# Four picks of the V side multiplied together, one in each quarter of the TensorE array, instead of two

### Which function is being tuned?

```python
def peer(h, w_pq, sub_keys, u_tab, v_tab):              # h (B,S,D), 8 heads, top 16
    q = (h @ w_pq).reshape(B, S, PEER_HEADS, 2, PEER_QDIM // 2)
    sc = jnp.einsum('bshpd,hpnd->bshpn', q, sub_keys)
    s1, i1 = lax.top_k(sc[..., 0, :], PEER_TOPK)
    s2, i2 = lax.top_k(sc[..., 1, :], PEER_TOPK)
    ...                                                  # top 16 of the sums of pairs
    top_s, pos = lax.top_k(cand, PEER_TOPK)
    eidx = jnp.take_along_axis(cidx, pos, axis=-1)
    gate = jax.nn.softmax(top_s, axis=-1).astype(h.dtype)
    ...                                                  # for each block of 128 tokens
        a = jax.nn.gelu(jnp.einsum('bqd,bqkd->bqk', xb, u_tab[e]), approximate=False)
        return jnp.einsum('bqk,bqkd->bqd', g * a, v_tab[e])
```

### What was edited?

The picks go through `weigh` four at a time, at every fourth pick, where before they went two at a time. `weigh` itself is as it was: it waits for the V slots of all the picks it is given, then goes over the two halves of the width, and in each over the picks. The same matmuls are done, in another order; `v_used` still counts each pick. Ring sizes, gathers and all other engines' programs are as before.

```diff
@@ the TensorE program, in the loop over slots @@
                     if k == 2 and 0 <= i < TURNS:
                         turn_coef(i)
-                    if g >= 0 and p % 2:
-                        weigh(g, (p - 1, p))
+                    if g >= 0 and p % 4 == 3:
+                        weigh(g, range(p - 3, p + 1))
                     if i + 3 < TURNS:
                         if 5 <= k < 9:
                             query_products(i + 3, range(2 * k - 10, 2 * k - 8))
```

### What did one profiled run look like?

One profiled execution on the slowest core, in us unless ns is written; L12 is line 12 of the kernel. 1 busy time (PEld: TensorE's weight loads), 2 busy tenths in 40 slices (PEclk: granted clock), 3 DMA queues, 4 the chain that ended last, 5 costly groups with the idle time before them and its releaser, 6 DMA issues.

```text
span 1852.2 us, 16470 instructions
## 1 busy us (share of the span) xinstructions
PE 1317.6 (71%) x5162; PEld 571.7 (31%) x5162; DVE 1016.8 (55%) x3010; ACT 418.5 (23%) x1007; POOL 973.4 (53%) x1028
## 2 busy tenths in 40 slices
PE   6888487877667676888866668797966585556555
PEld 2454233543222222345321223364321131112111
DVE  0011866565634427566665466657676666666641
ACT  1453112541201012065130103253131020011000
POOL 0000466455553536666665566654666666666663
PEclk9888688888877878989887778898987677777668
DMA  9826899899999999999999999998999999999996
GB/s 347 311 85 216 314 396 403 321 339 349 387 400 339 383 367 354 408 408 374 386 399 403 406 405 396 405 393 295 371 389 404 386 351 392 392 397 361 378 364 237
DMA packets 218745, 667.14 MB, mean 360 GB/s; under 512 B 22724, under 2 KB 52132, under 8 KB 218660
## 3 DMA queue, kind: packets, MB, share of 16 engines
q0 software_dynamic: 147456, 536.94, 75.1%
q1 hardware_dynamic: 71204, 129.16, 19.1%
HBM read 664.97 MB, written 1.05 MB: 360 GB/s over the span
## 4 chain that ended last, share of the span: by engine, by line
PE 30%; DMA 17%; DVE 15%; issue 12%; POOL 10%; another core or an unknown queue 8%; ACT 4%; SPq 2%; POOLq 0%; DVEq 0%; ACTq 0%
PE y L1595 8%; DVE ring L1155 7%; DMA ring<-in_u_tab,uidx 6%; DMA wo<-in_w_ada 6%; POOL ring L593 5%; POOL ring L581 5%; DMA ring<-in_v_tab,vidx 5%; PE m L1371 3%; PE m L1307 3%; PE qb L1544 2%; PE m L1263 2%; PE m L1261 2%; PE m L1486 2%; PE m L1456 1%
## 5 line engine op out<-in xcount | busy, mean ns | idle before, releaser
L581 POOL DMA_INDIRECT ring<-in_u_tab,uidx x512 | 488.9, 955 | 565.5 <-DVE ring L1155 233.9
L1595 PE MATMUL y<-ring,place 128*32 128x512 f32 x2048 | 602.4, 721 | 230.0 <-DMA ring<-in_v_tab,vidx 124.0
L1155 DVE SCALAR_TENSOR_TENSOR ring<-ring,hp 128x1024 f32<-128x1024 f32 x512 | 613.0, 1214 | 244.6 <-DMA ring<-in_u_tab,uidx 151.6
L593 POOL DMA_INDIRECT ring<-in_v_tab,vidx x512 | 484.3, 946 | 291.2 <-issue 144.6
L1595 PEld LDWEIGHTS y<-ring,place 128*32 128x32 f32 x2048 | 117.3, 122 | 548.8 <-issue 544.3
L1544 PE MATMUL qb<-wpq,hT 128*128 128x256 f32 x512 | 138.3, 409 | 4.4 <-ACT hT L814 3.2
L1544 PEld LDWEIGHTS qb<-wpq,hT 128*128 128x128 f32 x512 | 96.7, 201 | 81.2 <-issue 70.6
L927 DVE TENSOR_TENSOR modc<-m,colT 128x4 f32<-128x4 f32 x24 | 3.9, 161 | 193.3 <-PE m L1273 173.4
L724 ACT ACTIVATE cdiag<-cst,wdT 128x128 f32<-128x128 f32 x248 | 80.5, 394 | 43.2 <-PE m L1371 24.2
L1307 PE MATMUL m<-win,hT 128*128 128x480 f32 x192 | 87.9, 602 | 2.4 <-ACT hT L654 2.4
L857 ACT ACTIVATE gexp<-best,nbest 128x16 f32<-128x16 f32 x32 | 9.8, 308 | 285.7 <-DVE nbest L1122 167.0
(11 more groups left out here) (220 smaller groups left out, 1366.9 us busy)
## 6 DMA issues: line engine op xcount, KB each, us to landing
wo<-in_w_ada SPq DMA_DIRECT2D x30, 1024.0 KB
wpq<-in_w_pq SPq DMA_DIRECT2D x28, 1024.0 KB
win<-in_w_in SPq DMA_DIRECT2D x32, 720.0 KB
ring<-in_w_ada SPq DMA_DIRECT2D x18, 1024.0 KB, 8.9
wo<-in_w_o SPq DMA_DIRECT2D x32, 512.0 KB
ring<-in_u_tab,uidx POOLq DMA_INDIRECT x512
ring<-in_v_tab,vidx POOLq DMA_INDIRECT x512
small<-in_w_uq SPq DMA_DIRECT2D x2, 768.0 KB
```

The costliest lines, as they stand in the source:

```text
L581: nc.gpsimd.indirect_dma_start(out=ring[:, n % UR, :], out_offset=None, in_=u_flat, in_offset=bass.IndirectOffsetOnAxis(ap=uidx[:, g % 2, ...
L593: nc.gpsimd.indirect_dma_start(out=ring[:, UR + n % VR, :], out_offset=None, in_=v_flat, in_offset=bass.IndirectOffsetOnAxis(ap=vidx[:, g ...
L1155: v.scalar_tensor_tensor(ring[:, n % UR, :], ring[:, n % UR, :], 1.0, HP[:, :], ALU.mult, ALU.mult, accum_out=dots[:, g % 2, k:k + 1]).the ...
L1595: e = mm(Y[n][lo:lo + QUAD, :], place[:, g % 2, run_of(k), :], ring[:, UR + (g * TOPK + k) % VR, n * 512:(n + 1) * 512], start=False, stop ...
```

### How fast was the old version?

| | |
|---|---|
| median of 3 runs | 1854.5 us (1850.17 to 1855.94) |
| profiled execution, its own time | 1854.11 us |
| span in the profile | 1852.2 us |
| granted TensorE clock, mean | 0.823 of full |
| TensorE matmul busy | 1317.6 us (71%) |
| VectorE busy | 1016.8 us (55%) |
| GpSimd busy | 973.4 us (53%) |
| ScalarE busy | 418.5 us (23%) |
| moved by DMA | 667.14 MB, 360 GB/s over the span |

### What happened to the run time?

Run time went up by 1.8%.

The kernel with four picks at a time takes 1891.68 us (median of 10 runs) where the one before took 1852.24 us in the same comparison (median of 10): a ratio of 1.018, with a 95% interval of 1.0132 to 1.0227. It is slower by 33 us (by the ratio) to 39 us (by the medians).

What follows compares the result with a forecast made beforehand. DMA (the gathers) was taken as the first limit, TensorE only the second. Terms: -14 us (rate), -8 (coefficients), +6 (V slots), so 1838 us, between 1800 and 1872; faster 0.56, within 0.3% 0.20, slower 0.24.

Steps and rivals of the forecast that it cites:

- The four quarters do run together: In TensorE's pick matmuls: four quarters overlap as in the adaLN product, twelve records in the 1.84 us of eight.
- a four costs about 1.9 us at full clock: In `weigh` on TensorE: four picks cost about 1.9 us, where a pair takes 1.84 us at full clock.
- TensorE sheds 235 to 465 us: TensorE busy time: 256 pairs become 128 groups, 1.84 to 3.63 us saved each, estimated 300 us in all.
- most of the 235 us would not show: TensorE's shed busy time: nearly all of it lies in the shadow of the gathers.
- the price of the shallower ring: V slots: four gathers sure in flight, where it was six; GpSimd's 30.5 us wait for TensorE doubles, costing 6 us.
- The rival named in the prediction: GpSimd's in-order gathers: V stalls delay U gathers, DMA runs dry; 77 us less 22, 1909 us; slower overall 0.24.
- Fourteen microseconds: Stages where TensorE holds up the rate: 300 us at 350 GB/s going at 385, at most 27 us, half counted.
- Eight microseconds: Turning of coefficients: no wait for picks 12 and 13 ahead, VectorE released sooner, about 8 us over 32 turns.
- Less TensorE work does mean more half clock: TensorE's clock: less work means more time at half clock; no size given.

Runs made afterwards that it cites:

- the base for it: Kernel before, pairs and eight V slots, with the ten-slot kernels' savings of room (attention keys of one block, sub-keys of half the heads): ratio 0.9993.

### Why was the prediction wrong?

**The main cause.** The forecast was 1838 us, between 1800 and 1872; 1891.68 were measured. The change makes the kernel 1.8% slower because V slots come free later in TensorE's list. The first two picks of each four are multiplied two places later than before, so with eight slots the slack between the freeing of the tightest slot and GpSimd's next gather into it shrinks from seven picks to five. GpSimd issues two gathers for a pick at 1.24 us each when nothing stops it, so the slack shrinks from about 17 to about 12 us, an estimate. TensorE is away from these matmuls, standing or at other work, for over 10 us at 16 places before and at 51 after (counted in the timelines from 220 us on). When the slack runs out GpSimd stops, and the U gathers stop with it. Its waits for these matmuls rise from 75.6 to 233.5 us, and in one stretch of nine microseconds DMA moves 62 GB/s where it moved 410. Two runs show the cause apart from the rest: two pairs one behind the other at the later place, with nothing else of the change, cost 1.84%; pairs at their old places with six slots in place of eight, which gives the same slack of five, cost 1.39%, with 278.5 us of that wait. That the later place costs is shown by the first, and that fewer free V slots cost is shown by the second; that the later place costs through the V slots is concluded from the two and from the waits, and two runs with other slacks do not fit a simple rule (see what stays open).

**What was right.** The four quarters do run together. The forecast was that a four costs about 1.9 us at full clock and that TensorE sheds 235 to 465 us; sixteen records take 1.92 us where eight took 1.91, and the busy time falls by 235 us, from 602.4 to 367.4. That is the low end, since more of it now runs at half clock (mean granted clock 0.752 in place of 0.823): a four takes 2.87 us in the mean where a pair took 2.35. The Trainium skill says the same in "TensorE: Matmul & The Clock Gate", Part 3: Packing small matmuls: tiles in different column groups overlap, and a pack lasts as long as one matmul plus about 4 ns for each further tile. By that rule the two further quarters are nearly free, and this trace agrees, 1.92 against 1.91 us. Also right was that most of the 235 us would not show, since gathers bound the kernel.

**The step that failed: the price of the shallower ring.** The prediction let GpSimd's wait for TensorE double and charged 6 us, because most of it would hide behind queued gathers. It had read the wait from 700 us on, 30.5 us; there it became 151.0, five times as much, and over the run it tripled, from 75.6 to 233.5. Of the 157.9 us more, 127.6 were taken off the wait for U slots, and the rest did not hide. In the two runs above, the price of the short slack alone was 26 us (1.39%) and 34 us (1.84%), not 6. The prediction counted how many gathers are sure to be in flight while a group waits for its data, four in place of six. What counts is how long TensorE can stay away from these matmuls before the gathers stop, and where in its list they stand. The rival named in the prediction (GpSimd stalls on V, the U gathers come late, DMA runs dry) is what happened, though smaller than it was given: it named 1909 us, 55 over the kernel before, and 33 to 39 were measured.

**The gains that didn't come.** Fourteen microseconds were expected from stages where TensorE holds up the rate, 341 GB/s between 1220 and 1290 us. That stretch fell to 329 GB/s. In it GpSimd's wait for V slots rose from 6.3 to 21.0 us, and its wait for U slots fell from 12.7 to 4.3. So what counted there was when TensorE came to these matmuls, and less work on them bought nothing. Eight microseconds were expected since the turning of the coefficients no longer stands behind a wait for picks 12 and 13. With that one pair alone moved behind it the ratio was 0.9978 (0.9952 to 1.0005), so anything from a gain of 9 us to nothing; a gain of that size may exist on its own. In the changed kernel TensorE's wait at that step grew instead, to 52.8 us for the coefficients where it was 33.9; that they come late because the U gathers do is likely, but not shown.

**The clock.** Less TensorE work does mean more half clock, but that isn't what costs: with two matmuls of zeros added behind each four the clock was 0.820 and TensorE's busy time 1310.1 us, both nearly as before, and the time 1914.45 us, 3.35% over the kernel before. The pairs with six slots were slow at a clock of 0.815.

**What stays open.** Slack fits the loss from seven picks to five, not the whole curve. With ten slots pairs have a slack of nine and are 2.55% slower than with eight; fours have seven and are 2.26% slower. On ten slots fours and pairs are thus even within their intervals, which fits the cause but doesn't prove it, since giving the fours back a slack of seven did not give back the time. Two more slots are themselves harmful: the wait moves to the U ring, with pairs from 225.3 to 317.0 us. Why that costs more than it saves was not tried further. Nor does a single late pair in each turn, with a slack of five for it, cost anything that can be measured; GpSimd waits 35 us longer for V slots and 37 us less for U slots. So the price isn't the sum of equal shares for each late pair. Nor is it known what makes some of TensorE's long absences, such as the stop of 11.13 us at 807 to 818 us.

### What carries over to other kernels?

Work that frees the buffers of a transfer is worth more by its place in an in-order list than by its duration: before batching such work, count for each buffer how many steps pass between its freeing and the next request for it, and compare that time with the longest stretch in which the engine is away. Making it twice as dense saved nothing here, where transfers bound, and each step by which it comes later is taken from the slack. When one queue issues the gathers of two rings, a stop on one ring stops the other, and a wait that shrinks on one side (here the U slots, 234 to 106 us) while it grows on the other (the V slots, 76 to 234 us) is the mark of this. What it costs is read from all of that queue's waits together.

### What did the runs show of the hardware?

Four 128x32 float32 matmuls of 512 columns in four quarters take the time of two: 1.92 us for sixteen records, 1.91 us for eight, both at full clock.

More V slots made the kernel slower, 2.55% for two more, with the base for it at 0.9993; I had expected it to be neutral or a gain.

Some releases come long after the end that the profile gives to the matmul before them. In the kernel after, the last query product of a turn ends by the profile at 1391.3 us, and ScalarE and SyncE, which wait for it, both go on only at 1403.75 us; the chain of waits calls this "another core or an unknown queue":

```profile
1387.89 15.84 another core or an unknown queue
1404.87 3.69 PE y L1595 x16
```

Such pieces are 8% of the chain before and 16% after, but 8% with six slots, which is nearly as slow as the change, and 16% with one pair late, which costs nothing. They don't follow the time, and what they are was not found.
